# Running sums of the decay: fp32 products replaced by three bf16 parts made on GpSimd

### Which function is being tuned?

```python
gate_logits = (g_a @ gla_wa2 + gla_ba).astype(jnp.float32)
log_alpha = (jax.nn.log_sigmoid(gate_logits) / 16.0).reshape(B, T, 4, 48)
# for each chunk:
b = jnp.cumsum(lai, axis=2)
# scores and outputs use exp(b_i - b_j), the state is scaled by exp(b_last)
...
x = x + gate1 * (concat(pool, retention, gla) @ w_out)
h = rms_norm(x, norm2_g) * (1 + scale2) + shift2
u = causal_depthwise_conv(h @ w_up)          # width 3
x = x + gate2 * ((silu(g) * a) @ w_down)     # a, g = halves of u
```

### What was edited?

The logarithm's result, fp32, is split by four GpSimd operations into three bf16 parts: the value rounded to bf16, the remainder rounded to bf16, and what is left. They stand in GpSimd's program after F and ahead of the norm product. TensorE multiplies each part with a bf16 copy of the triangular matrix and of the column of ones (entries of 1/16, which bf16 holds exactly) and adds the three in PSUM. Its wait moves from the logarithm to the last GpSimd operation. The constants move from the fp32 table to the bf16 table, and the zeroed, padded buffer is now the bf16 one.

```diff
-for _nm, _n in (("tri", 128), ("fac", 8), ("gamc", 2), ("invf", 24), ("one", 1)):
+for _nm, _n in (("fac", 8), ("gamc", 2), ("invf", 24)):
-for _nm, _n in (("ident", 128), ("causal", 128), ("Pcur", 512), ("Pprev", 512), ("Pfirst", 512)):
+for _nm, _n in (("ident", 128), ("causal", 128), ("Pcur", 512), ("Pprev", 512), ("Pfirst", 512), ("tri", 128), ("one", 2)):
...
-    spb = CB.alloc(4 * 64 * 4, F32, "p (h d) -> p h d", h=4)
+    spb = CB.alloc(4 * 48 * 4, F32, "p (h d) -> p h d", h=4)
+    spp = CB.alloc(3 * 4 * 64 * 2, BF16, "p (s h d) -> p s h d", s=3, h=4)
...
 def pool_iter(e, l, t):
...
+        if in_c(t):
+            e.wait_ge(a_spb.sem, n + 1); e.wait_ge(p_cs.sem, n)
+            if n == 0:
+                e.wait_ge(v_zero.sem, 1)
+            g_sp.up(e.tensor_copy(spp[:, 0, :, 0:48], spb))
+            e.wait_ge(g_sp.sem, 4 * n + 1)
+            g_sp.up(e.tensor_tensor(spb, spb, spp[:, 0, :, 0:48], ALU.subtract))
+            e.wait_ge(g_sp.sem, 4 * n + 2)
+            g_sp.up(e.tensor_copy(spp[:, 1, :, 0:48], spb))
+            e.wait_ge(g_sp.sem, 4 * n + 3)
+            g_sp.up(e.tensor_tensor(spp[:, 2, :, 0:48], spb, spp[:, 1, :, 0:48], ALU.subtract))
         if st_duo(t - 1) is not None:
...
     def pe_cs(e, n):
-        e.wait_ge(a_spb.sem, n + 1)
-        e.matmul(ps[6][:, 192:384], tri, spb[:, :, 0:48], start=True, stop=True)
+        if n == 0:
+            e.wait_ge(d_cbt.sem, 16)
+        e.wait_ge(g_sp.sem, 4 * n + 4)
+        for i in range(3):
+            e.matmul(ps[6][:, 192:384], tri, spp[:, i, :, 0:48], start=(i == 0), stop=(i == 2))
         for q in range(2):
-            ins = e.matmul(ps[6][:, 384 + q:385 + q], spb[:, 2 * q:2 * q + 2, :], one32, start=True, stop=True)
+            for i in range(3):
+                ins = e.matmul(ps[6][:, 384 + q:385 + q], spp[:, i, 2 * q:2 * q + 2, :], one, start=(i == 0), stop=(i == 2))
         p_cs.up(ins)
...
 def act_iter(e, l, t):
...
+            e.wait_ge(g_sp.sem, 4 * n)
-            a_e1.up(e.activation(spb[:, :, 0:48], ps[6][:, 0:192].rearrange("p (h d) -> p h d", h=4), AF.Exp, scale=-1.0))
+            a_e1.up(e.activation(spb, ps[6][:, 0:192].rearrange("p (h d) -> p h d", h=4), AF.Exp, scale=-1.0))
             e.wait_ge(a_e1.sem, n + 1)
-            a_spb.up(e.activation(spb[:, :, 0:48], spb[:, :, 0:48], AF.Ln, bias=onec, scale=1.0))
+            a_spb.up(e.activation(spb, spb, AF.Ln, bias=onec, scale=1.0))
...
     def dve_program():
-        e.memset(spb, 0.0)
+        e.memset(spp, 0.0)
```

More of the change, by code:

```diff
@@ L69, in put @@
         dst[:, o:o + n] = arr
-    put(CT, ct, "tri", -tri / 16.0)
     fac = np.zeros((128, 8))
@@ L81, in host_consts @@
     put(CT, ct, "invf", (10000.0 ** (-np.arange(0, 48, 2) / 48.0))[None, :])
-    put(CT, ct, "one", -1.0 / 16.0)
+    put(CBT, cb, "tri", -tri / 16.0)
+    put(CBT, cb, "one", -1.0 / 16.0)
     put(CBT, cb, "ident", np.eye(128))
@@ L195, in build @@
     onesb = CB.alloc(128 * 2, BF16)
-    posi = CB.alloc(16 * 4, I32)
     kcol = CB.alloc(8 * 4, F32)
@@ L209, in build @@
     Pfirst = cbv("Pfirst").rearrange("p (g i) -> p g i", g=4)
-    tri = ct("tri"); fac = ct("fac"); gamc = ct("gamc"); invf = ct("invf"); one32 = ct("one")
+    tri = cbv("tri"); one = cbv("one")[:, 0:1]; fac = ct("fac"); gamc = ct("gamc"); invf = ct("invf")
     cstab = CB.alloc(16 * 48 * 4, F32, "p (t s i) -> p t s i", t=16, s=2)
@@ L302, in build @@
     posf = TB_.alloc(16 * 4, F32)
+    posi = TB_.alloc(16 * 4, I32)
     ang = TB_.alloc(384 * 4, F32, "p (t i) -> p t i", t=16)
@@ L340, in build @@
         "v_n2 v_hal v_conv v_dn v_ob")
-    g_h2, g_am, g_zero, g_F, g_n1, g_R, g_rbf, g_kp, g_wo, g_n2, g_act, g_last = sems("g_h2 g_am g_zero g_F g_n1 g_R g_rbf g_kp g_wo g_n2 g_act g_last")
+    g_sp, g_h2, g_am, g_zero, g_F, g_n1, g_R, g_rbf, g_kp, g_wo, g_n2, g_act, g_last = sems("g_sp g_h2 g_am g_zero g_F g_n1 g_R g_rbf g_kp g_wo g_n2 g_act g_last")
     def nn(value):
```

### Where does the old version spend its time?

How to read it: one execution, slowest core, us unless ns; L and a number is a source line. 1 busy time by engine, 2 the same in 40 slices (tenths; PEclk the granted TensorE clock), 3 DMA queues, 4 the chain that set the end, 5 groups by cost and what they waited for, 6 DMA issues and landing times.

```text
span 1652.6 us, 29105 instructions; the slowest of 8 cores (1639.5 to 1652.6 us)
## 1 busy us (share of the span) xinstructions
PE 1507.1 (91%) x10157; PEld 884.8 (54%) x10240; DVE 1048.6 (63%) x1452; ACT 758.9 (46%) x1201; POOL 724.3 (44%) x573
## 2 busy tenths in 40 slices
PE   0288999999999899999998999998999989999998
PEld 0266777774444344444445677776544434444457
DVE  5365666657777255999325667666777722788744
ACT  3354555663666313666205555656355420445422
POOL 1274333374777443776516433337244441344401
PEclk9999999999999899999999999999999999999999
DMA  9974220015777645676483000002344452644272
GB/s 271 187 202 87 49 40 14 2 28 125 153 153 156 126 104 93 148 144 141 82 148 83 2 2 2 2 2 40 64 77 76 77 95 36 112 81 72 35 171 119
DMA packets 39933, 148.59 MB, mean 90 GB/s; under 512 B 5232, under 2 KB 5488, under 8 KB 37872
## 3 DMA queue, kind: packets, MB, share of 16 engines
q0 software_dynamic: 25968, 90.27, 32.7%
q1 hardware_dynamic: 13392, 54.10, 10.2%
q10 hardware_dynamic: 432, 2.36, 0.4%
HBM read 228.57 MB, written 8.39 MB: 143 GB/s over the span
## 4 chain that ended last, share of the span: by engine, by line
PE 72%; DVE 12%; DMA 6%; issue 5%; ACT 2%; POOL 1%; SPq 0%; DVEq 0%; ACTq 0%; POOLq 0%
PE ps L846 27%; PE ps L652 15%; PE ps L862 11%; PE ps L661 6%; DVE arena L1365 3%; DMA arena<-ada_w 3%; PE ps L922 3%; DVE arena L1368 3%; DMA arena<-w_down 3%; DVE arena L1367 2%; PE ps L779 1%; PE ps L812 1%; PE ps L805 1%; PE ps L647 1%; DVE arena L1258 1%
## 5 line engine op out<-in xcount | busy, mean ns | idle before, releaser
L846 PE MATMUL ps<-arena 128*128 128x512 bf16 x2758 | 607.6, 379 | 5.8 <-DVE arena L1368 1.8
L846 PEld LDWEIGHTS ps<-arena 128*128 128x128 bf16 x2816 | 274.1, 98 | 338.6 <-issue 11.1
L572 POOL TENSOR_TENSOR arena<-arena 128x1024 bf16<-128x1024 f32 x88 | 208.0, 2364 | 268.4 <-ACT arena L1125 268.4
L652 PE MATMUL ps<-arena 128*128 128x384 bf16 (+1 forms) x1792 | 300.6, 320 | 0.1
L1365 DVE SCALAR_TENSOR_TENSOR arena<-ps,arena 128x1023 f32<-128x1023 f32 x176 | 225.0, 1278 | 98.1 <-ACT arena L1117 98.0
L1117 ACT ACTIVATE arena<-ps,arena 128x1024 f32<-128x1024 f32 x176 | 212.3, 1206 | 153.3 <-PE ps L846 153.2
L1368 DVE SCALAR_TENSOR_TENSOR arena<-ps,arena 128x1022 f32<-128x1022 f32 x176 | 224.7, 1277 | 9.4 <-issue 0.2
L862 PE MATMUL ps<-arena 128*128 128x512 bf16 x904 | 206.5, 389 | 15.1 <-DMA arena<-w_down 9.7
L652 PEld LDWEIGHTS ps<-arena 128*128 128x128 bf16 x1792 | 171.9, 100 | 87.7 <-issue 2.3
L1384 DVE SCALAR_TENSOR_TENSOR arena<-ps,arena 128x512 f32<-128x512 f32 (+2 forms) x80 | 50.5, 642 | 227.7 <-PE ps L862 168.3
L862 PEld LDWEIGHTS ps<-arena 128*128 128x128 bf16 x924 | 92.0, 100 | 127.8 <-issue 25.7
(11 more groups left out here) (171 smaller groups left out, 1848.9 us busy)
## 6 DMA issues: line engine op xcount, KB each, us to landing
arena<-w_up POOLq DMA_DIRECT2D x88, 512.0 KB, 5.8
arena<-ada_t SPq DMA_DIRECT2D x48, 512.0 KB, 4.0
arena<-w_down POOLq DMA_DIRECT2D x32, 704.0 KB, 10.5
arena<-w_in POOLq DMA_DIRECT2D x16, 644.0 KB, 21.1
arena<-ada_w SPq DMA_DIRECT2D x16, 512.0 KB, 17.9
arena<-ada_w POOLq DMA_DIRECT2D x32, 256.0 KB, 5.7
outT<-arena SPq DMA_DIRECT2D x7, 1024.0 KB, 4.1
arena<-xT SPq DMA_DIRECT2D x6, 1024.0 KB, 13.7
```

The costliest lines, as they stand in the source:

```text
L572: g_act.up(e.tensor_tensor(actb[:, j, :], Y[:, j % 2, 0, :], Y[:, j % 2, 1, :], ALU.mult))
L652: ins = e.matmul(ps[bank][:, 0:c1 - c0], hT[:, c // 2 % 2, k, 128 * (c % 2):128 * (c % 2) + 128], Win[:, k, c0:c1], start=(k == 0), stop=( ...
L846: ins = e.matmul(PAIR[u % 3][:, 512 * tb:512 * tb + 512], wu[:, J % 3, k, 128 * q:128 * q + 128], src[:, k, :], start=(k == 0), stop=(k == ...
```

### How fast was the old version?

| What | Value |
|---|---|
| time, median of 3 runs | 1656.75 us |
| profiled execution, its own time / its span | 1653.76 us / 1652.6 us |
| spans of the 8 cores | 1639.5 to 1652.6 us |
| mean granted TensorE clock, 8 cores | 0.986 to 0.992 |
| TensorE products busy | 1507.1 us (91%) |
| VectorE busy | 1048.6 us (63%) |
| ScalarE busy | 758.9 us (46%) |
| GpSimd busy | 724.3 us (44%) |
| chain that ended last: TensorE / VectorE / DMA | 72% / 12% / 6% |
| L667, 64 fp32 products of 192 columns | 326 ns each (median) |
| L669, 128 fp32 products of one column | 250 ns each (median) |
| ScalarE's wait at L1022 for L669 | 114.8 us over 32 times |

### Faster or slower?

Change in run time: +1.3%.

The changed kernel took 1677.76 us (median of 4 runs, 1676.47 to 1679.57) beside 1656.47 us before (median of 4): 21 us slower, ratio 1.0127, 95% interval 1.0109 to 1.0144. The forecast was 1661.5 us with a range to 1668.

What follows compares the result with a forecast made beforehand. TensorE was taken to set the pace. Odd chunks -3.4, even chunks with modulation products -0.4, other even chunks +5, first chunks +3.6 and their neighbours +0.8 gave +5.6 us; forecast 1661.5 us, range 1653.5 to 1668.

Steps and rivals of the forecast that it cites:

- That the bf16 products save 0.28 us in each chunk, 9 us: TensorE's running sums: a bf16 block of about 0.38 us replaces 0.66 us of fp32 work in 32 chunks.
- That TensorE waits for the parts in the even chunks: Even chunks without modulation products: 0.8 us stall, 0.5 lost net, +5 us over ten; four with them keep about 0.1.
- The estimate of 2.35 us for this distance: End of the logarithm to first product: four dependent GpSimd operations, hand-overs at both ends and the first weight load.
- That the chunk t = 0 of each layer loses 1.8 us and the two beside it 0.2 each: Layer starts: GpSimd's earlier queue work delays the parts; +3.6 us for two first chunks, +0.8 for four beside them.
- That TensorE's clock stays as it is: TensorE throughout: an unstated assumption; the prediction names no clock change and gives it no size.
- That the odd chunks keep their 0.28 us, because the longer GpSimd queue hides in its idle time: Odd chunks from the third on: logarithm over 3 us early, so 12 chunks save 3.4 us; FFN hand-over perhaps excepted.
- That nothing but the wait matters in the even chunks: Even chunks: the only loss counted was TensorE's stall for the parts, 0.5 us net each without modulation products.
- The other side, faster at 1652 us if the short GpSimd operations and hand-overs took only 1.7 us together: Even chunks hardly stall and most chunks keep 0.28 us, giving 1652 us; chance of faster 0.15.

### Why was the prediction wrong?

The forecast was 5 us slower (its terms add up to 5.6); it measured 21 us slower. The direction was right and the size was not. The main cause of the measured time is that certain instructions of VectorE are held up while GpSimd reads SBUF. The split, four short GpSimd operations in each chunk, lengthened VectorE's work without adding an instruction to it, directly and by moving GpSimd's norm product 1.9 us later, onto VectorE's rotary pair (a subtraction and an addition between SBUF tiles). With the split running but read by no one, and the fp32 products as before, the kernel was already 1.0102 of the time before. VectorE's busy time on core 0 shows it: 1048.6 us before, 1048.3 with the bf16 products and no split, 1087.0 with the split in its place, 1054.5 with the norm products ahead of it.

In this section a chunk is named by its iteration t. The running sums are the products that were changed; the transposes that follow them need VectorE's rotary pair. With odd t GpSimd makes its norm product of 2048 elements; with even t VectorE scales the normalized input, and the logarithm that the sums need ends shortly before them.

By differences of ratios to the time before, each difference uncertain by 4 to 5 us, the 21 us are built so:

- The bf16 products save 7 us (0.9958 when they run alone, on fixed data).
- The four operations of the split, placed behind the norm product and read by no one, cost 8 us (1.0004 against 0.9958).
- The norm product pushed behind them costs 12 us (1.0077 against 1.0004).
- TensorE's wait for the parts costs 8 us (1.0127 against 1.0077).

The terms close because each kernel is compared with the next; in another order the single prices would differ, as the wait and the split's own operations overlap.

The steps of the forecast:

- **That the bf16 products save 0.28 us in each chunk, 9 us** was right in kind and nearly in size. With the products alone on fixed data the kernel gained 7.0 us, and the distance from the sums to the transposes fell from 7.65 to 7.37 us.
- **That TensorE waits for the parts in the even chunks** was right: the forecast had 0.8 us of stall, and the first product now starts 2.55 us after the logarithm's end where it started 1.55 us after it, 1.0 us more. The estimate of 2.35 us for this distance was 0.2 too small: a 192-element subtraction took 0.55 us and a cast 0.34, not half of what the 384-element ones take (0.42 and 0.27), and the gaps between them were 0.13 us and not 0.19.
- **That the chunk t = 0 of each layer loses 1.8 us and the two beside it 0.2 each** was right for t = 0 of layer 1: the first product came 3.18 us after the logarithm's end and not 1.13, 2.05 us more where 2.1 were forecast before the saving. It was wrong for the chunk before it. At t = -1 of layer 1 the logarithm had ended only 0.14 us ahead of the sums; with the split it is 2.55, 2.4 us more.
- **That TensorE's clock stays as it is** was not said, but every term goes by it, and it did not hold. From the sums at t = -1 of layer 1 to those at t = 2, core 0 took 55.3 us and not 47.3: 8.0 us more where the forecast had 2.2. In each of these three iterations its mean granted clock was 0.90 or 0.91 (1.00, which is 2.4 GHz, before the change), and cores that had 1.00 in the same iteration took 1.69, 1.66 and 1.67 us less. So 5.0 of the 8.0 us go with the clock, and the 3.0 that remain are near the forecast in their sum, though not in their parts: at t = 1 the transposes came 1.3 us later, behind the norm product. Both stalls are tied to the clock: with the wait for the parts taken out, the iteration t = -1 had 1.00 on all eight cores (0.90 or 0.91 on seven of them in the change), and with the norm products ahead of the split as well, t = 1 had 1.00 on all eight (0.91 on all eight with them behind it). On the mean of the eight cores the three iterations lost 6.7 us.
- **That the odd chunks keep their 0.28 us, because the longer GpSimd queue hides in its idle time**: this is the step that failed. GpSimd had the idle time, but its norm product did not have the place. Before, it ended 0.1 us ahead of VectorE's rotary subtraction (945.22 and 945.36 us in layer 1 at t = 3), which was held by GpSimd's shorter state product alone and lasted 0.87 us. Started 1.9 us later, it held that subtraction for 2.10 us, made the transposes 0.36 us later than before and ate the saving of 0.28 as well, 0.64 us in each such iteration; at t = 14 the transposes came 1.1 us later. Putting the norm products back ahead of the split brought the transposes to 7.37 us and took 12 us off the kernel, an estimated 1.7 of them by the clock. The row to read was VectorE's, not GpSimd's: an operation between two SBUF tiles that began right behind the norm product, and that already took 0.87 us beside the state product where the shortest of its kind takes 0.36.
- **That nothing but the wait matters in the even chunks**: also wrong, but hidden. The four operations stretch VectorE's scaling of eight instructions from 2.66 to 3.55 us. With the wait in place this costs nothing further, since TensorE is stalled 1.0 us by the parts anyway and VectorE catches up. Without the wait the transposes come 8.20 us after the sums and not 7.37, 0.8 us later, and that is why taking the wait away gave back 8 us and not more.
- **The other side, faster at 1652 us if the short GpSimd operations and hand-overs took only 1.7 us together**, did not come: they took 2.55 us. Even with no wait at all the kernel with its split in place was slower than before (1.0077).

The Trainium skill, in SBUF — State Buffer, section Who interferes with whom, says that a VectorE instruction in a two-port mode contends with GpSimd, and that `tensor_scalar` is among those that can enter such a mode. VectorE's scaling is a `tensor_scalar` with one SBUF input. Replacing the two subtractions by casts left the scaling at 3.11 us, between 2.66 and 3.55, so casts and subtractions of GpSimd both held it, which agrees; that VectorE's instruction was in such a mode no run here shows.

Where the 21 us stand, by the profiled executions of both kernels and on the mean of eight cores: 6.7 us in the first three iterations of layer 1, 5.7 in its iterations t = 2 to 13, but only 1.2 in the same 15 iterations of layer 0; 4.8 between layer 0's last sums and layer 1's first ones, of which 2.4 are the wait at t = -1 of layer 1 and 1.1 the late transposes at t = 14 of layer 0; and 3.1 ahead of the first sums and behind the last. One thing stays open: layer 0's first three iterations differ by several us between cores in either kernel, so their part was not split by cause.

### What carries over to other kernels?

Work moved to GpSimd is not free because GpSimd is idle: look at what VectorE does at that moment, and at what GpSimd's next long operation will cover once it starts later. In the timeline, VectorE instructions between SBUF tiles that last longer than the shortest of their kind mark the overlap, and a busy time that rises with an unchanged count of instructions is the sign of it (here 38 us). If such work must go there, put it behind the long operation when its reader can wait (12 us here, on fixed data), or cut the long one in pieces (8 us here). Before crediting a saving on TensorE, count the dependent chain that feeds it, here 2.2 us of GpSimd for 0.28 us of TensorE.

### What did the runs show of the hardware?

- A VectorE subtraction of two SBUF tiles (128x192) took 0.36 us free and up to 4.38 us under a 4.53 us GpSimd product. VectorE instructions that read PSUM and SBUF kept their 0.55 us under it.
- VectorE's scaling of one SBUF tile (128x256, fp32 to bf16) took 0.40 us free and up to 0.77 beside a GpSimd subtraction of 0.55 us; casts of 0.35 us held it less.
- Cut in four, GpSimd's product of 2048 elements took 5.07 us and not 4.53, and VectorE got one instruction in between two pieces.
- Half the elements took GpSimd about two thirds of the time: 192 per partition took 0.55 us for an fp32 subtraction and 0.34 for a cast, where 384 took 0.83 for an fp32 product and 0.54 for a cast.
- Nine bf16 products (three of 192 columns, six of one) took 0.41 us by the distance of starts, three fp32 ones (one of 192, two of one) 0.68 us.
- In layer 1's first iterations of the changed kernel an iteration with a mean granted clock of 0.90 or 0.91 took 1.66 to 1.69 us longer than the same one at 1.00 on another core.
